# Seven products for eight in five K-tile pairs of the last down projection

## The edit

The down projection of layer 1 is walked in another order, and five of its 22 pairs of K tiles (p = 0 to 4) are computed with seven products of quarters where there were eight, for each of the two pairs of column blocks (j = 0 and 1). A fast step takes two chunks at once (the same rows of both column blocks). A quarter is one half of the tokens, one K tile of the pair and one block of 512 columns. The weight differences that this needs (four tiles of 128x512) are formed by GpSimd in three instructions (one of 128x1024 and two of 128x512), rounded by ScalarE in two of 128x1024, and VectorE makes their low parts in two more of that size. The differences of the activations are made once, on VectorE and ScalarE, during chunks 8 to 17. Four banks are shared sums that are added to the residual at the end of each j. A load into a slot that a fast chunk has held waits for GpSimd's last instruction on it. The two blocks of j = 0 have one plain step (two chunks) between two fast ones, those of j = 1 two plain steps.

```diff
+FAST = 5
+DOWN_STEPS = (
+    [(p, False) for p in range(FAST, 15)]
+    + [(FAST + 10 + k // 2 if k % 2 else k // 2, k % 2 == 0) for k in range(2 * FAST - 1)]
+    + [(p, False) for p in range(19, FC)],
+    [(p, False) for p in range(FAST, FAST + 2)]
+    + [(FAST + 1 + k // 3 * 2 + k % 3 if k % 3 else k // 3, k % 3 == 0) for k in range(3 * FAST)]
+    + [(p, False) for p in range(17, FC)],
+)
+LAST_STEPS = 3
+DOWN_CHUNKS = [(j, half, p, fast) for j, steps in enumerate(DOWN_STEPS)
+               for p, fast in (steps[:-LAST_STEPS] if j else steps) for half in range(2)]
+DOWN_CHUNKS += [(1, half, p, fast) for half in range(2) for p, fast in DOWN_STEPS[1][-LAST_STEPS:]]
+DOWN_FAST = [i for i, (_, half, _, fast) in enumerate(DOWN_CHUNKS) if fast and half == 0]
+DOWN_ENDS = {(j, half): [i for i, chunk in enumerate(DOWN_CHUNKS) if chunk[:2] == (j, half)] for j in range(2) for half in range(2)}
+PLAIN_BANKS, SHARED_BANKS = ((2, 6), (0, 4)), ((0, 1, 4, 5), (2, 3, 6, 7))
+FLIPS = (17, 25, 52, 60)
+FOLDS = ((0, 3), (3, FAST))
+FOLD_FULL, FOLD_SUMS, FOLD_HI, FOLD_LO = (8, 12), (10, 14), (11, 15), (13, 17)
+SHARED_AT = (42, 78)
...
+    shared_w, _ = place("shared_w", [P, 4, NB], F32, buf_g_at)
+    shared_hi, _ = place("shared_hi", [P, 4, NB], F32R, xs_at)
+    shared_lo, _ = place("shared_lo", [P, 4, NB], F32R, xs_at + 4 * NB * 4)
+    fold_hi, fold_at = place("fold_hi", [P, 3, FAST, P], F32R, xs_at + 8 * NB * 4)
+    fold_lo, _ = place("fold_lo", [P, 3, FAST, P], F32R, fold_at + 3 * FAST * P * 4)
...
+                for i, (j, half, p, _) in enumerate(DOWN_CHUNKS):
+                    if i >= RING and DOWN_CHUNKS[i - RING][3]:
+                        sp.wait_ge(shared_made, 2 * DOWN_FAST.index((i - RING) // 2 * 2) + 2)
+                    load(w_down[l], ph.q_down, i, slice((2 * j + half) * NB, (2 * j + half + 1) * NB), p)
+                    if i in (0, 8):
...
+        def shared_sums(k, q, c):
+
+            minus = nc.gpsimd.tensor_tensor
+            s, turn = c % RING, q + c // RING
+            for u in range(2):
+                pool.wait_ge(landed[s + u], 16 * (turn + 1))
+            if k:
+                pool.wait_ge(shared_split, 2 * k)
+            else:
+                pool.wait_ge(sums_lo, 2 * len(FOLDS))
+            if k == FAST:
+                pool.wait_ge(shared_added, 1)
+            minus(shared_w[:, 0:2, :], raw[:, s + 1, :, :], raw[:, s:s + 2, 0, :], ALU.subtract).then_inc(shared_made, 1)
+            pool.wait_ge(shared_made, 2 * k + 1)
+            minus(shared_w[:, 2, :], raw[:, s + 1, 1, :], shared_w[:, 0, :], ALU.subtract).then_inc(second_made, 1)
+            pool.wait_ge(second_made, k + 1)
+            minus(shared_w[:, 3, :], raw[:, s, 1, :], shared_w[:, 2, :], ALU.subtract).then_inc(shared_made, 1)
+
+        for k, c in enumerate(DOWN_FAST):
+            shared_sums(k, phases[1].q_down, c)
+            if k == FAST:
+                store(0)
+                store(1)
+        store(2)
...
+        def shared_round(k, q, c):
+
+            s, turn = c % RING, q + c // RING
+            eng.wait_ge(landed[s], 16 * (turn + 1))
+            eng.wait_ge(chunk_used, RING * (turn - 1) + s + 1)
+            act_f(w_hi[:, s, 1, :], raw[:, s, 1, :], ACT.Copy).then_inc(hi_ready, 1)
+            if k:
+                eng.wait_ge(shared_used, k)
+            for e in range(2):
+                eng.wait_ge(shared_made, 2 * k + e + 1)
+                act_f(shared_hi[:, 2 * e:2 * e + 2, :], shared_w[:, 2 * e:2 * e + 2, :], ACT.Copy).then_inc(shared_rounded, 1)
+
+        def copy_first(j):
+
+            eng.wait_ge(shared_used, FAST * (j + 1))
+            eng.wait_ge(shared_split, 2 * FAST * (j + 1))
+            act_f(shared_w[:, 3, :], ps[:, SHARED_BANKS[j][0], :], ACT.Copy).then_inc(first_copied, 1)
...
+        def product(bank, x, w, start, stop):
+
+            (x_hi, x_lo), (hi, lo) = x, w
+            mm(ps[:, bank, :], x_hi, hi, start=start, stop=False)
+            mm(ps[:, bank, :], x_hi, lo, start=False, stop=False)
+            return mm(ps[:, bank, :], x_lo, hi, start=False, stop=stop)
+
+        def shared_products(k, q, c, j, p):
+
+            first, last = k % FAST == 0, k % FAST == FAST - 1
+            one, five, six, seven = SHARED_BANKS[j]
+            left, right = PLAIN_BANKS[j]
+
+            def x(t, u):
+                return tokens(0, t, CT * p + u), tokens(1, t, CT * p + u)
+
+            def fold(m):
+                return fold_hi[:, m, p, :], fold_lo[:, m, p, :]
+
+            def w(c, u):
+                return w_hi[:, c % RING, u, :], w_lo[:, c % RING, u, :]
+
+            def shared(m):
+                return shared_hi[:, m, :], shared_lo[:, m, :]
+
+            pe.wait_ge(lo_ready, RING * q + c + 1)
+            product(one, x(0, 0), w(c, 0), first, last)
+            product(left, x(0, 1), w(c, 1), False, False).then_inc(chunk_used, 1)
+            pe.wait_ge(lo_ready, RING * q + c + 2)
+            product(right, fold(2), w(c + 1, 1), False, False).then_inc(chunk_used, 1)
+            pe.wait_ge(shared_split, 2 * k + 1)
+            product(seven, fold(1), shared(1), first, last)
+            product(five, x(1, 0), shared(0), first, last)
+            pe.wait_ge(shared_split, 2 * k + 2)
+            product(six, fold(0), shared(2), first, last)
+            product(left + 1, x(1, 1), shared(3), False, False).then_inc(shared_used, 1)
...
+                    if i == DOWN_ENDS[1, 0][0]:
+                        pe.wait_ge(shared_added, 1)
+                    if i == DOWN_FAST[0]:
+                        pe.wait_ge(acc_drained, ph.n_down)
+                        pe.wait_ge(sums_lo, 2 * len(FOLDS))
+                    if i == DOWN_FAST[FAST]:
+                        pe.wait_ge(acc_drained, ph.n_down + 2)
+                    ends = DOWN_ENDS[j, half]
+                    if not fast:
+                        chunk_rows(ph.q_down, i, CT * p, PLAIN_BANKS[j][half], i == ends[0], i == ends[-1], i == len(DOWN_CHUNKS) - 1)
+                    elif half == 0:
+                        shared_products(DOWN_FAST.index(i), ph.q_down, i, j, p)
...
+        def fold_full(g):
+
+            lo, hi = FOLDS[g]
+            if g == 0:
+                eng.wait_ge(chunk_used, RING * phases[1].q_down)
+            x = act[:, CT * lo:CT * hi, :, :].bitcast(F32)
+            step(tt(full[g][:, :, :, :, :].rearrange("p k u t n -> p (k u) (t n)"), x[:, :, 0, :], x[:, :, 1, :], ALU.add))
...
+        def fold_sums(g):
+
+            f, to = full[g], sums[g]
+            step.sync()
+            step(tt(to[:, 3, :, :], f[:, :, 0, 1, :], f[:, :, 1, 1, :], ALU.add))
+            step(tt(to[:, 1, :, :], f[:, :, 0, 0, :], f[:, :, 0, 1, :], ALU.subtract))
+            step.sync()
+            step(tt(to[:, 0, :, :], to[:, 3, :, :], f[:, :, 0, 0, :], ALU.subtract))
+            step.sync()
+            tt(to[:, 2, :, :], f[:, :, 1, 0, :], to[:, 0, :, :], ALU.subtract).then_inc(sums_made, 1)
...
+        def shared_lows(k, q, c):
+
+            s, turn = c % RING, q + c // RING
+            eng.wait_ge(hi_ready, RING * turn + s + 1)
+            tt(w_lo[:, s, 1, :], raw[:, s, 1, :], w_hi[:, s, 1, :].bitcast(F32), ALU.subtract).then_inc(lo_ready, 1)
+            for e in range(2):
+                eng.wait_ge(shared_rounded, 2 * k + e + 1)
+                two = slice(2 * e, 2 * e + 2)
+                tt(shared_lo[:, two, :], shared_w[:, two, :], shared_hi[:, two, :].bitcast(F32), ALU.subtract).then_inc(shared_split, 1)
+
+        def add_shared(j, part):
+
+            _, five, six, seven = SHARED_BANKS[j]
+            left, right = x_nat[:, 2 * j, :, :], x_nat[:, 2 * j + 1, :, :]
+            if part == 0:
+                eng.wait_ge(first_copied, j + 1)
+                eng.wait_ge(x_natural, 4 * (j + 1))
+                step(tt(left[:, 0, :], left[:, 0, :], shared_w[:, 3, :], ALU.add))
+                step(tt(shared_w[:, 0, :], shared_w[:, 3, :], ps[:, six, :], ALU.add))
+                step.sync()
+                step(tt(shared_w[:, 1, :], shared_w[:, 0, :], ps[:, seven, :], ALU.add))
+            else:
+                step.sync()
+                step(tt(right, right, shared_w[:, 0:2, :], ALU.add))
+                step(tt(left[:, 1, :], left[:, 1, :], shared_w[:, 1, :], ALU.add))
+                step.sync()
+                tt(right, right, spread(ps[:, five, :], 2), ALU.add).then_inc(shared_added, 1)
+                eng.wait_ge(shared_added, j + 1)
+
+        def add_plain(b):
+
+            j, half = b // 2, b % 2
+            bank = PLAIN_BANKS[j][half]
+            eng.wait_ge(chunk_used, RING * phases[1].q_down + DOWN_ENDS[j, half][-1] + 1)
+            x = x_nat[:, b, :, :]
+            tt(x, x, ps[:, bank:bank + 2, :], ALU.add).then_inc(acc_drained, 1)
...
+                for i, (j, half, p, fast) in enumerate(DOWN_CHUNKS):
+                    if fast and half:
+                        shared_lows(DOWN_FAST.index(i - 1), ph.q_down, i)
+                    else:
```

(113 more changed lines are left out.)

## The computation

```python
D_MODEL = 2048; SEQ = 256; D_FF = 11 * D_MODEL // 4      # 5632

def conv_ffn(h, w_up, conv_w, conv_b, w_down):
    u = causal_dwconv(h @ w_up, conv_w, conv_b)
    gate, val = jnp.split(u, 2, axis=-1)
    return (jax.nn.gelu(gate) * val) @ w_down            # (256 x 5632) @ (5632 x 2048)

x = x + conv_ffn(rmsnorm(x, norm_ffn[l]), ffn_w_up[l], ffn_conv_w[l], ffn_conv_b[l], ffn_w_down[l])
```

## Baseline

| what | us |
|---|---|
| time, median of 3 runs | 2196.69 (2196.67 to 2197.14) |
| profiled execution: its own time | 2196.69 |
| profiled execution: its span | 2194.9 |
| TensorE matmul busy | 2188.5 (100%) |
| VectorE busy | 1464.6 (67%) |
| ScalarE busy | 1204.0 (55%) |
| GpSimd busy | 16.5 (1%) |
| TensorE's share of the chain that ended last | 98% |

### Its profile

How to read it: one execution, slowest core, us unless ns; L and a number is a source line. 1 busy time by engine, 2 the same in 40 slices (tenths; PEclk the granted TensorE clock), 3 DMA queues, 4 the chain that set the end, 5 groups by cost and what they waited for, 6 DMA issues and landing times.

```text
span 2194.9 us, 28877 instructions
## 1 busy us (share of the span) xinstructions
PE 2188.5 (100%) x9974; PEld 1823.6 (83%) x9974; DVE 1464.6 (67%) x1889; ACT 1204.0 (55%) x1529; POOL 16.5 (1%) x48
## 2 busy tenths in 40 slices
PE   9999999999999999999999999999999999999999
PEld 8888888888888888888888888888888888888887
DVE  7877766677767676555566676676767676765444
ACT  6554455666666665444455555555666666654343
POOL 2000000000000000000000000000000000000000
PEclk9999999999999999999999999999999999999999
DMA  7666667778787777666676787567777777777665
GB/s 274 218 214 200 204 209 224 233 234 249 229 256 230 248 232 251 213 199 208 209 242 201 234 263 240 191 212 249 231 248 233 248 235 243 244 240 232 217 213 163
DMA packets 269346, 500.02 MB, mean 228 GB/s; under 512 B 18928, under 2 KB 56832, under 8 KB 269136
## 3 DMA queue, kind: packets, MB, share of 16 engines
q1 hardware_dynamic: 267408, 492.78, 71.1%
q0 software_dynamic: 1424, 5.60, 0.7%
q10 hardware_dynamic: 432, 0.56, 0.1%
HBM read 457.15 MB, written 41.71 MB: 227 GB/s over the span
## 4 chain that ended last, share of the span: by engine, by line
PE 98%; DVE 1%; DMA 0%; ACT 0%; issue 0%; DVEq 0%
PE ps L907 21%; PE ps L909 21%; PE ps L908 21%; PE ps L889 8%; PE ps L890 8%; PE ps L891 8%; PE ps L866 5%; PE ps L870 3%; PE ps L955 0%; PE ps L1002 0%; PE ps L931 0%; DMA x_res<-x_t 0%; DVE w_lo L1147 0%; PE ps L956 0%; PE ps L945 0%; DMA raw<-w_in 0%
## 5 line engine op out<-in xcount | busy, mean ns | idle before, releaser
L1147 DVE TENSOR_TENSOR w_lo<-raw,w_hi 128x1024 fp32r<-128x1024 f32 x782 | 951.9, 1223 | 642.8 <-ACT w_hi L510 629.4
L510 ACT ACTIVATE w_hi<-raw 128x1024 fp32r<-128x1024 f32 x782 | 820.4, 1057 | 718.8 <-PE ps L909 324.8
L907 PE MATMUL ps<-w_hi,xs 128*128 128x512 f32 x2048 | 798.8, 390 | 0.3 <-DVE w_lo L1147 0.3
L909 PE MATMUL ps<-w_hi,xs 128*128 128x512 f32 x2048 | 796.8, 389 | 0.0
L908 PE MATMUL ps<-w_lo,xs 128*128 128x512 f32 x2048 | 796.7, 389 | 0.0
L907 PEld LDWEIGHTS ps<-w_hi,xs 128*128 128x128 f32 x2048 | 384.5, 188 | 80.1 <-DVE w_lo L1147 1.0
L909 PEld LDWEIGHTS ps<-w_hi,xs 128*128 128x128 f32 x2048 | 384.4, 188 | 79.9
L908 PEld LDWEIGHTS ps<-w_lo,xs 128*128 128x128 f32 x2048 | 384.5, 188 | 79.6
L889 PE MATMUL ps<-w_hi,act 128*128 128x512 f32 x808 | 314.6, 389 | 0.1
L891 PE MATMUL ps<-w_hi,act 128*128 128x512 f32 x808 | 314.4, 389 | 0.0
L890 PE MATMUL ps<-w_lo,act 128*128 128x512 f32 x808 | 314.3, 389 | 0.0
(11 more groups left out here) (203 smaller groups left out, 1099.8 us busy)
## 6 DMA issues: line engine op xcount, KB each, us to landing
raw<-w_up SPq DMA_DIRECT2D x352, 512.0 KB, 4.4
raw<-w_in SPq DMA_DIRECT2D x191, 512.0 KB, 4.5
raw<-w_down SPq DMA_DIRECT2D x176, 512.0 KB, 4.6
turn_line<-cross SPq DMA_DIRECT2D x284, 128.0 KB, 2.5
h<-turn_line SPq DMA_DIRECT2D x71, 512.0 KB, 5.9
raw<-w_out SPq DMA_DIRECT2D x64, 512.0 KB, 4.6
prob_line<-probs_t SPq DMA_DIRECT2D x12, 192.0 KB, 3.6
probs<-prob_line SPq DMA_DIRECT2D x3, 768.0 KB, 6.4
```

Source lines behind the costliest of these rows:

```text
L510: act_f(w_hi[:, s, :, :], raw[:, s, :, :], ACT.Copy).then_inc(hi_ready, 1)
L907: mm(out, x_hi, w_hi[:, s, u, :], start=first and u == 0, stop=False)
L909: ins = mm(out, x_lo, w_hi[:, s, u, :], start=False, stop=last and u == CT - 1)
L1147: tt(w_lo[:, s, :, :], raw[:, s, :, :], w_hi[:, s, :, :].bitcast(F32), ALU.subtract).then_inc(lo_ready, 1)
```

## A guess before measuring

TensorE was taken to bound the stage, its matmuls without idle time. 2196.7 us less 6.8 us for 30 matmuls, plus 1.6 us of waits, gives 2191.5 us, range 2189.5 to 2198.5 us.

## Timing with the edit

The kernel now needs 0.53% more time.

| | before | after |
|---|---|---|
| time, median | 2196.70 us (2196.67 to 2197.14) | 2208.48 us (2206.32 to 2210.34) |
| ratio to before, 95% interval | | 1.0053 [1.0039, 1.0067] |
| profiled execution: time, span | 2196.69, 2194.9 us | 2210.34, 2208.6 us |
| TensorE matmuls | 9974 | 9944 |
| GpSimd busy | 16.5 us | 83.7 us |

The kernel became slower by 11.8 us. The 30 matmuls are gone as counted, and they alone would have made it faster, so what was lost is larger than the 11.8 us. Adding up, from 1950 us to the end, how much later each matmul starts than 0.2266 us after the one before it gives 0.0 us before and 20.0 us after: 10.6 us of it before 2066 us, in the first pair of column blocks, and 9.4 us behind, in the second. 20.0 - 6.8 = 13.2 us, against a difference of the two profiled spans of 13.7 us (the profiled execution is the slowest of the four after).

What follows compares the result with a forecast made beforehand.

Steps and rivals of the forecast that it cites:

- The gain: Ten fast steps of layer 1's down projection: 24 matmuls become 21 in each, 30 less, 6.8 us, all on the end-setting path.
- GpSimd's time: GpSimd's three subtractions in a fast step: 2.7 us if as fast as VectorE, 5.4 us at half its speed.
- 1.6 us for all waits: Added in the forecast sum; the text expects about 1.5 us of stalls and waits at the seam of the column pairs.
- The turn of the ring in the first column pair: Slots free after GpSimd's last difference, next chunks land in 4.7 to perhaps 5.5 us; a fast and plain step allow 10.2.
- the case it went by: First column pair, GpSimd at 5.4 us a step: the ring cycle is 10.9 us against 10.2 us.
- its rival: GpSimd and VectorE exclude each other: cycle about 13 us, three cycles lose near 3 us each, about 2199 us; no separate chance.
- The some 3 us of lead: First column pair: some 3 us of lead absorb what the 10.9 us cycle exceeds 10.2 us by.
- The second column pair: Plain steps between fast ones leave VectorE and ScalarE more room; no loss was given for this pair.
- The seam and the end: About 1.5 us of stalls and waits where the column pairs meet; third block's store starts some 7 us before last matmul ends.

## Review

### Why the prediction was wrong

It forecast 2191.5 us; the kernel went from 2196.70 to 2208.48 us. The main cause of the 11.8 us is that GpSimd, which forms the weight differences, and VectorE, which makes the low parts, held each other up when both read two tiles. The differences came late, and TensorE waited 20.0 us in all (in the profiled execution), against the 6.8 us that it had less to do. With fills that read nothing in place of GpSimd's subtractions, and the same waits, the time was 2191.62 us.

**The gain.** It was said that 30 matmuls less give 6.8 us, all on the path that sets the end. That held: with the four differences formed by VectorE the kernel takes 2189.92 us, 6.6 us less than before (2196.5 us), and TensorE is late by 0.3 us in all.

**GpSimd's time, the step that failed.** For its three subtractions in a fast step (one pair of K tiles with seven products) it was taken as between that of VectorE and twice it, 2.7 to 5.4 us, and that the two engines keep each other out was kept as the less likely way. So the sum had 1.6 us for all waits (the text before it says about 1.5), and they were 20.0 us. The three instructions were busy for 6.7 us and took 6.9 us from first to last. Undisturbed they would take about 4.8 us, an estimate from the trace and inside what was said; the other 2.1 us are put down to VectorE. An instruction of GpSimd and one of VectorE that both read two tiles did not run side by side: VectorE's 128x512 subtraction, 684 ns by itself, took 2274 ns, and GpSimd's, about 1.1 us by the same estimate, took 1.6 to 2.2 us. The fills show it: 4.85 us in total, reading nothing, with every wait kept, they gave 2191.62 us against 2208.48 us. They free both engines at once, so what GpSimd's longer chain and what VectorE's held-up instructions cost by themselves stays open. The page "SBUF — State Buffer" of the Trainium skill, section "Who interferes with whom", says that a VectorE instruction with two SBUF inputs contends with a GpSimd instruction that reads SBUF and not with one that only writes it; both halves agree with these runs (2274 ns beside the subtractions, 684 ns beside the fills).

**The turn of the ring in the first column pair.** Between two fast steps lies one plain step here, and the prediction had the right loop: GpSimd's last difference frees the ring slots, a pair of chunks lands some 5.5 us later, and all that has 10.2 us. It made it 10.9 us at most in the case it went by, and about 13 us in its rival, in which the engines keep each other out. It measured 13.1 us on average and cost 10.6 us, close to the 9 us of the rival: the chain of waits in this stretch is GpSimd, landing, GpSimd, with nothing of TensorE in it. The some 3 us of lead that were to absorb the rest were not there: in the first fast step VectorE's last low part was done at 2009.44 us and TensorE took it up at 2009.87 us, 0.4 us later, and in the next fast step it already waited. With the hold on the slots alone taken away (GpSimd reading data that does not change), the time fell to 2199.36 us, and in its trace TensorE's waits here from 10.6 to 4.5 us.

**The second column pair, a step that was passed over.** The prediction said that the plain steps leave room, and neither it nor its rival had a loss for this pair, where two plain steps lie between two steps with seven products. But the pair lost 9.4 us with 15.6 us to a turn. ScalarE and VectorE do their work in order, so the roundings of the next plain chunks stood behind one that waited for GpSimd, and the loads behind their low parts: in three of four turns 6.3 to 7.3 us of GpSimd, 1.1 of ScalarE, 1.2 and 2.3 of VectorE, 5.0 to 8.3 us of landing, 16.1 to 19.4 us a turn; the fourth, of 20.6 us, ran through the hold on the slots and two landings one behind the other. This is read from the chain of waits, and no run changes that order alone. It is why the rival, too, at 2199 us, was 9.5 us short of the result.

**The seam and the end.** The prediction counted with some loss where the first pair of column blocks ends and the second begins, and with none at the end. Neither cost anything that the traces show: no matmul is late between 2066 and 2099 us, and the last matmul starts 3.5 to 3.6 us before the end of the span in both kernels.

### What to carry to other kernels

As this case shows it, work that is moved to GpSimd beside a VectorE that subtracts SBUF tiles from SBUF tiles is paid for by both: add to GpSimd's own time the VectorE instructions that fall into it, and to VectorE's the GpSimd instruction that it must let finish. Compare that with leaving the work on VectorE, which here had room for it (busy 70% of the span in that run, 2189.92 us). And when a slower engine is put between the landing of a buffer and its release, sum the whole turn of the ring (landing, that engine, and whatever queues in order behind it) against the time the bound engine takes for a turn; busy shares do not show it.

### What the runs showed of the hardware

A GpSimd subtraction of 128x1024 float32 takes 2.40 us where no subtraction of VectorE is running as it begins; VectorE takes 1.22 us for one. The Trainium skill has 4497 ns against 2293 ns for an addition of twice the length ("GPSIMD Engine Reference", section "Elementwise — side-by-side cycle accounting"), about the same ratio of two. A fill of 128x1024 on GpSimd takes 0.95 to 0.96 us each time, also beside VectorE's subtractions. And not every VectorE instruction is in the way: at 2082.36 us, after the change, GpSimd's 128x1024 began while VectorE was adding a result from PSUM to a tile in SBUF (until 2084.17 us), and it took 2.41 us, as long as undisturbed.

A stall of TensorE costs more than the wait: the first matmul behind one is followed about 0.1 us later than usual (2022.10 to 2022.44 us after the change, where 0.227 us is usual). And in the run in which GpSimd subtracted data that does not change and held no slot, the clock of TensorE fell once. Its timeline, 2139 to 2146 us:

```profile
2138.67 0.40 PE L1017 MATMUL ps<-shared_hi,act 128*128 128x512 f32 x1
2140.91 0.50 PE L1015 MATMUL ps<-shared_hi,fold_hi 128*128 128x512 f32 x1 [1.84 <-DVE shared_lo L1514]
2141.24 0.44 PE L1016 MATMUL ps<-shared_lo,fold_hi 128*128 128x512 f32 x1
2141.47 0.63 PE L1017 MATMUL ps<-shared_hi,fold_lo 128*128 128x512 f32 x1
2141.90 0.63 PE L1015 MATMUL ps<-shared_hi,act 128*128 128x512 f32 x1
...
2144.46 0.59 PE L1004 MATMUL ps<-w_hi,act 128*128 128x512 f32 x1
2144.88 0.40 PE L1005 MATMUL ps<-w_lo,act 128*128 128x512 f32 x1
```

Matmuls start 0.43 us apart instead of 0.227, the lower of the clock's two levels (1.2 GHz instead of 2.4); the granted clock between 2141 and 2145 us is 0.57 on average, and 1.00 before and behind. It came behind waits of TensorE, of 0.75 and 1.84 us last. Eight matmuls were slowed by 0.2 us each, 1.6 us in all. The profile after, with as long waits, shows none of it. The times of the kernels in which TensorE waits spread more, 2197.48 to 2203.06 us in this run against 2189.57 to 2190.28 us with the differences on VectorE, but the clock is not shown to be the reason: an execution of 2202.03 us had a mean granted clock of 1.000, and after the change the fastest execution (2206.32 us) had 0.998 and the slowest (2210.34 us) 1.000.
